# Decoder trunk on one core: the output projection with the PSUM bank as outer loop of each third, the residual added bank by bank

**Profile.** The page is one execution under the profiler, slowest core; times in us unless marked ns, Lnnn a source line. Parts: engine busy times, 40 slices in busy tenths (PEclk is TensorE's granted clock), DMA queues, the critical chain, the costliest instruction groups (busy, mean ns, idle before and its releaser), DMA issues.

```text
span 1166.4 us, 13512 instructions
## 1 busy us (share of the span) xinstructions
PE 1030.8 (88%) x4782; PEld 749.2 (64%) x4782; DVE 695.3 (60%) x1098; ACT 505.2 (43%) x722; POOL 319.5 (27%) x496
## 2 busy tenths in 40 slices
PE   7999999976998998666988966999999999997997
PEld 4555555534766767544777734887777777755885
DVE  0222222225777786754566455988888888864563
ACT  1333223224332334044222135887788888752111
POOL 0122333332739993100011122322222442210000
PEclk9999999987998999787999997999999999997999
DMA  9000000001010001727000295999999999864421
GB/s 346 27 23 22 24 23 5 5 4 19 1 38 1 1 2 55 165 73 245 37 37 19 106 340 165 348 368 370 353 356 365 358 361 379 312 254 181 166 105 55
DMA packets 72027, 178.27 MB, mean 153 GB/s; under 512 B 22563, under 2 KB 30822, under 8 KB 71942
## 3 DMA queue, kind: packets, MB, share of 16 engines
q1 hardware_dynamic: 54448, 155.14, 37.4%
q0 software_dynamic: 9776, 16.94, 4.0%
q10 hardware_dynamic: 7734, 5.31, 1.8%
HBM read 162.46 MB, written 31.07 MB: 166 GB/s over the span
## 4 chain that ended last, share of the span: by engine, by line
PE 30%; DMA 13%; DVE 6%; issue 3%; ACT 2%; POOL 0%; SPq 0%; POOLq 0%; DVEq 0%; ACTq 0%
DMA RQKV<-in_w_dram 5%; PE PS L1738 4%; PE PS L1740 4%; PE PS L1739 4%; PE PS L1993 3%; PE PS L1994 3%; PE PS L1995 3%; DMA R<-in_w_dram 3%; PE PS L1465 2%; PE PS L1466 2%; DMA R<-xf_scratch,sm 2%; PE PS L1467 2%; DMA y_scratch<-R,sm 2%; PE PS L1733 1%; PE PS L1440 1%
## 5 line engine op out<-in xcount | busy, mean ns | idle before, releaser
L422 PE MATMUL PS<-R 128*128 128x480 f32 x336 | 138.7, 567 | 0.0
L1608 POOL DMA_INDIRECT y_scratch<-R,sm x32 | 47.6, 1487 | 223.9 <-ACT R L1625 216.7
L422 PEld LDWEIGHTS PS<-R 128*128 128x128 f32 x336 | 62.9, 190 | 66.1 <-issue 66.1
L704 ACT ACTIVATE R<-PS,small 128x128 f32<-128x128 f32 (+7 forms) x64 | 47.4, 740 | 118.8 <-DVE small L722 106.8
L774 PE MATMUL PS<-RQKV 96*128 96x512 f32 (+3 forms) x192 | 76.2, 508 | 2.1 <-PEq L80 2.1
L799 PE MATMUL PS<-RQKV,R 128*128 128x128 f32 x576 | 76.8, 280 | 1.2 <-DVE R L750 1.2
L1740 PE MATMUL PS<-R_r 128*128 128x512 f32 x192 | 76.1, 397 | 0.0
L1740 PE MATMUL PS<-RQKV_r,R_r 128*128 128x512 f32 x192 | 75.2, 392 | 0.0
L799 PEld LDWEIGHTS PS<-RQKV,R 128*128 128x128 f32 x576 | 71.4, 197 | 1.6 <-issue 1.4
L185 POOL TENSOR_TENSOR R<-R,small 128x768 f32<-128x768 f32 x15 | 27.1, 1809 | 159.3 <-DVE R L373 158.8
L1465 PE MATMUL PS<-RQKV_r 128*128 128x512 f32 x128 | 53.6, 419 | 14.6 <-DVE R L1375 12.6
(11 more groups left out here) (397 smaller groups left out, 2520.5 us busy)
## 6 DMA issues: line engine op xcount, KB each, us to landing
RQKV<-in_w_dram SPq DMA_DIRECT2D x84, 512.0 KB, 7.1
R<-in_w_dram SPq DMA_DIRECT2D x44, 512.0 KB, 6.8
RQKV<-in_w_dram SPq DMA_DIRECT2D x21, 1024.0 KB, 14.6
R<-in_w_dram SPq DMA_DIRECT2D x11, 1024.0 KB, 14.8
R<-in_x_dram SPq DMA_DIRECT2D x16, 512.0 KB, 5.1
RQKV<-y_scratch SPq DMA_DIRECT2D x16, 512.0 KB, 5.7
R<-in_w_in_dram SPq DMA_DIRECT2D x8, 720.0 KB, 10.8
R<-in_w_out_dram SPq DMA_DIRECT2D x4, 1024.0 KB, 12.0
```

Of the source, the lines that this page charges most:

```text
L422: last = pe.matmul(zp[c], xT[t % 2][:, k * P:(k + 1) * P], win[:, k, c * ZC:(c + 1) * ZC], start=k == 0, stop=k == KD - 1)
```

**Timings so far.**

| | before |
|---|---|
| device time, median of 3 | 1168.07 us (1166.42 to 1169.97) |
| profiled execution, its own time | 1168.18 us |
| its span | 1166.4 us |
| PE busy | 1030.8 us (88%) |
| DVE busy | 695.3 us (60%) |
| ACT busy | 505.2 us (43%) |

**Reference program.**

```python
mix = jnp.concatenate([rms_norm(a, gm[:512]), rms_norm(g, gm[512:768]), rms_norm(s, gm[768:])], axis=-1)
h = h + mix @ w_out[i]                     # (1024 x 1024) @ (1024 x 1024), fp32
h = h + hierarchical_moe(rms_norm(h, ln2[i]), w_rg[i], b_rg[i], w_rexp[i], b_rexp[i], w1[i], w3[i], w2[i])
h = h + jax.nn.sigmoid(h @ w_pg[i] + b_pg[i]) * (p[i] @ w_ple[i])
```

**Change tried.** In each part of the output product the loop over the two banks is now outside the loop over the slices, so that a part does all its matmuls into bank 3 and then all into bank 4. Number, shapes and operands of the matmuls stay. At the end of the third part bank 3 signals a new semaphore, `dh0_psum`, and bank 4 signals `dh_psum`. The residual add is two instructions of 512 columns instead of one of 1024, each behind the semaphore of its bank; the first signals the new `dh0`, the second `dh`. TensorE waits for `dh0` ahead of bank 3 of the next tile, and for `dh` ahead of bank 4. ScalarE and everything else wait for `dh` and `dh_psum` as they did.

```diff
@@ d_dve
                 if t < NT:
-                    dve.wait_ge(s["dh_psum"], t + 1)
                     dve.wait_ge(s["dx_loaded%d" % t], 16)
-                    dve.tensor_tensor(h[:, t, :].rearrange("p (b n) -> p b n", b=2), h[:, t, :].rearrange("p (b n) -> p b n", b=2),
-                                      PS[:, 3:5, :], ALU.add).then_inc(s["dh"], 1)
+                    for b in range(2):
+                        dve.wait_ge(s[("dh0_psum", "dh_psum")[b]], t + 1)
+                        hb = h[:, t, b * 512:(b + 1) * 512]
+                        dve.tensor_tensor(hb, hb, PS[:, 3 + b, :], ALU.add).then_inc(s[("dh0", "dh")[b]], 1)
@@ d_pe
             def out_product(t, half):
 
-                for n, k in list(enumerate((2, 3, 4, 5, 6, 7, 0, 1)))[(0, 4, 6)[half]:(4, 6, 8)[half]]:
-                    if t == 0 and k < 2:
-                        pe.wait_ge(s["dw_hi"], k + 1)
-                        pe.wait_ge(s["dw_lo"], k + 1)
-                    hi, lo = [m[t % 2][:, k * P:(k + 1) * P] for m in (mixT_hi, mixT_lo)]
-                    for b in range(2):
+                order = list(enumerate((2, 3, 4, 5, 6, 7, 0, 1)))[(0, 4, 6)[half]:(4, 6, 8)[half]]
+                for b in range(2):
+                    if t >= 1 and half == 0:
+                        pe.wait_ge(s[("dh0", "dh")[b]], t)
+                    for n, k in order:
+                        if t == 0 and k < 2:
+                            pe.wait_ge(s["dw_hi"], k + 1)
+                            pe.wait_ge(s["dw_lo"], k + 1)
+                        hi, lo = [m[t % 2][:, k * P:(k + 1) * P] for m in (mixT_hi, mixT_lo)]
                         c = slice(b * 512, (b + 1) * 512)
                         pe.matmul(PS[:, 3 + b, :], hi, wout_hi[:, k, c], start=n == 0, stop=False)
                         pe.matmul(PS[:, 3 + b, :], hi, wout_lo[:, k, c], start=False, stop=False)
                         last = pe.matmul(PS[:, 3 + b, :], lo, wout_hi[:, k, c], start=False, stop=n == KD - 1)
-                if half == 2:
-                    last.then_inc(s["dh_psum"], 1)
+                    if half == 2:
+                        last.then_inc(s[("dh0_psum", "dh_psum")[b]], 1)
...
             for t in range(NT + 1):
                 if t < NT:
                     pe.wait_ge(s["dmixT"], t + 1)
-                    if t >= 1:
-                        pe.wait_ge(s["dh"], t)
                     out_product(t, 0)
```

More of the change, by code:

```diff
@@ L1134, in trunk_kernel @@
             "w_hi", "w_lo", "mixT_hi", "p_loaded", "wple_loaded", "pT_psum", "pT", "ple_psum", "ple", "wr_loaded", "const", "tok_zero", "s_tr",
-            "mix_ss", "mix_rms", "mixn", "mix_tr", "mixT", "h_psum", "h", "h_ss", "h_rms", "ln2b_loaded", "ple_stored0", "ple_stored1", "hn",
+            "mix_ss", "mix_rms", "mixn", "mix_tr", "mixT", "h0_psum", "h_psum", "h0", "h", "h_ss", "h_rms", "ln2b_loaded", "ple_stored0", "ple_stored1", "hn",
             "xf_stored0", "xf_stored1", "hn_tr", "hnT", "lg_psum", "lg", "mask", "rank_psum", "dest", "tok_stored", "tok_loaded", "tok_tr", "pT_stored",
```

**After the run.** Run time stayed within half a per cent, down by 0.41%.

| | before | after |
|---|---|---|
| device time, median of 16 | 1168.05 us (1166.42 to 1172.43) | 1164.62 us (1160.42 to 1168.98) |
| ratio after to before | | 0.9959, 95% interval 0.9945 to 0.9973 |
| span of the profiled execution | 1166.4 us | 1163.0 us |

A forecast was written before the change was run, and what follows sets the result against it. The prediction took the chain of waits between TensorE and VectorE, tile to tile through the output projection, as the bound. Its terms, 3.2 + 1.6 - 0.1 = 4.7 us, gave 1163.4 us, range 1160.8 to 1166.8 us.

The forecast's parts named there:

- A middle tile gives 0.54 us: Output projection, middle tiles: an add of 512 columns takes 0.68 us, so TensorE restarts 0.54 us earlier; six give 3.2 us.
- Finishing bank 3 earlier: Output projection, middle tiles: the product ends before VectorE is free, so an earlier end of bank 3 brings nothing.
- The first tile gives 1.6 us: First tile: VectorE waits for the product; bank 3 ends 1.36 us earlier, TensorE goes on at 552.65 instead of 554.22.
- The last tile: Last tile of the output projection: no matmul of this product follows; two adds take some 0.1 us more before the last routing.
- VectorE has room: Output projection: VectorE's own wait for the logits, 11.8 us in seven, shows room for earlier starts.
- the expert stage shifts whole: After the output projection: the expert stage starts behind the last routing, so it was expected to shift whole.
- The way to the other side: Middle tiles: busier TensorE gets its low clock in more stretches; two or three eat the gain, 1169 us; slower: chance 0.08.

**Why the prediction was right.**

The forecast was 1163.4 us, 4.7 us less than the kernel before. The median fell from 1168.05 to 1164.62 us, 3.4 us; the mean fell by 4.8 us (ratio 0.9959, interval 0.9945 to 0.9973, so 3.2 to 6.4 us). That the forecast lies within 0.1 us of the mean's 4.8 is luck at this width; what bears the forecast out are its steps, as the traces show them.

**The main cause.** TensorE and VectorE hand the work of this stage back and forth: logits, routing, residual add, next product. TensorE's next product writes the two PSUM banks that the add reads. Before, it had to wait for the whole add; now it waits for the first half of it. From the start of the add to TensorE's next matmul it was 1.37 us and is 0.84 us, in each of six tile changes; the tile went from 17.2 to 16.66 us. With the two half adds in place but TensorE waiting for the second of them, the kernel took 1168.70 us, ratio 1.0004 (0.9989 to 1.0019): no gain. The gain is TensorE's early start, and nothing else about the halves shows. The stage itself, from its first product's first matmul to the last add, says the same: 129.5 us with the whole change and 129.6 with the halves alone, but 134.6 with the order alone, 134.4 with TensorE waiting for the second half, and before the change 135.9, of which 1.64 are a stretch of low clock that only this trace of the five has after the first tile, so 134.3 without it.

**A middle tile gives 0.54 us, six give 3.2, and bank 4's add is long over before its first matmul.** Right: 0.53 us from the start of the add to TensorE's next matmul, and the second half add ended 2.4 us ahead of the first matmul into bank 4 (604.60 and 607.00). It stood on an estimate of 0.68 us for an add of 512 columns, from a line through 0.18 us for 32 and 1.22 us for 1024; measured were 0.686 us. The Trainium skill, "VectorE: DVE Perf Modes", section on the TRN2 errata, gives an fp32 `tensor_tensor` add of N columns (N + 151) / 0.96 ns, 691 ns for 512; worked out from it, an estimate, 1024 columns take 1224 ns. These traces agree within 1%, with 686 and 1220 ns for adds that read one operand from PSUM.

**Finishing bank 3 earlier brings nothing in a middle tile.** Right. There VectorE is still routing when the product ends: before, the last matmul began at 603.36 us and the add at 604.24, right behind the routing. With the new order of the matmuls alone, the add left whole, the kernel took 1169.75 us, ratio 1.0007 (0.9992 to 1.0022). With the old order and the add in halves it took 1163.96 us, ratio 0.9961 (0.9944 to 0.9977), which can't be told from the full change. The larger part of the diff, the loops turned around, is not what makes it faster.

**The first tile gives 1.6 us, since bank 3's add is done as TensorE finishes bank 4.** Right, and it is the one place where the order counts, since there no routing comes ahead of the add and VectorE waits for the product. In the kernel after, TensorE went from its last matmul at 554.30 to the next at 554.52 without a wait, where before the change it had stood from 552.65, the end of the first tile's product, until 554.22. From the end of that product to the next tile's add it was 17.09 us (552.65 to 569.74) and is 15.42 us (554.52 to 569.94): 1.67 us. With the old order and halves it was 15.98 us (552.45, by the same 0.23 us after its last matmul, to 568.43), so of the 1.67 us the halves give 1.1 and the order 0.6. That 0.6 us is read from single traces and is too small to show in the times.

**The last tile, where no product follows, costs 0.1 us.** Near, and too small to matter: from the start of the add to ScalarE's square it was 1.26 us (674.63 to 675.89) and is 1.32 us (669.90 to 671.22), 0.06 us more.

**VectorE has room, and the expert stage shifts whole.** VectorE still waits 11.7 us in seven for the logits, 11.8 before, so everything ahead of the logits moved with TensorE. That the shift arrives at the end was tested the other way round: one VectorE instruction of 0.70 us put ahead of the two adds moved them back by 0.73 us a tile, 5.1 us in seven tiles, and the kernel took 1170.41 us, ratio to the kernel before 1.0018 (1.0001 to 1.0035), 6.9 us over the changed kernel; from the two intervals I estimate 4.3 to 9.5 us. In the sum of the steps, 1.67 + 6 x 0.54 - 0.06 = 4.85 us gained in the stage stand beside 4.8 us between the means and 3.4 between the medians. That all of it arrives is borne out by this, but not shown to the last us.

**The way to the other side did not come about.** It was that a busier TensorE gets its low clock in two or three more stretches, and the time comes to 1169 us. By the price it used, 1.6 us each, one more would have left a gain, and even three give 1168.3 us and not 1169. The runs show no such tie. The granted clock in the mean of a run was 0.956 over the 35 runs of the kernel before and over the 16 of the kernel after, and 0.954 over the twelve with one more VectorE instruction ahead of the adds. After the first tile the kernel before had one tile of 18.84 us at a clock of 0.72 in part of it, the kernel after none, and the one with the added instruction had two, though TensorE waited more for the add there (12.4 us) than in the kernel after (8.0 us). What decides where such a stretch falls stays open. One such stretch made a tile 1.64 us longer, as much as three middle tiles of this change give.

**Where it could be misread.** The two profiled spans differ by 3.4 us, and the stage from the end of its first product to its last add by 6.6. Neither can be taken for the effect of the change, and that the first equals the difference of the medians is chance: 1.6 us of the 6.6 is the stretch of low clock in the trace of before, and 1.7 us of what is missing from the 3.4 had been lost before the first product of the stage, in code that both kernels share. Only many runs of each kernel tell the whole effect, and only the rows of the stage tell where it comes from.

**What to carry to other kernels.**

Where one engine reads a PSUM result of several banks and TensorE waits to write the same banks again, give each bank its own read and its own semaphore: TensorE goes on after the first bank's read, and the rest hides behind the matmuls into that bank (with the banks taking turns, three were enough here for a read of 0.69 us). The Trainium skill, "PSUM — Partial Sum Buffer", section on bank collisions, has semaphores guard PSUM by bank and quadrant of 32 partitions, or more simply by bank. What these traces show of it are matmuls into bank 3 from 604.16 us on while the add from bank 4 ran until 604.60. Ask first which engine is late when the result is finished: turning the loops so that one bank ends earlier can pay only where the reader is waiting and has a read of its own for that bank (the first tile, some 0.6 us in single traces), and pays nothing where the reader is busy with other work (the other seven).

**What the runs showed of the hardware.**

Two half adds back to back took 1.28 us together, though each took 0.686 us: the second started 0.6 us after the first, before that one had ended. So the cut cost 0.06 us over the 1.22 of the whole add, where two adds of 0.686 one behind the other would have cost 0.15.

The multiplication by 1.0 of 128 x 1024 fp32 in SBUF took 0.70 us, where 0.9 to 1.1 had been expected and the add of as many columns from PSUM took 1.22. The Trainium skill, "VectorE: DVE Perf Modes", section "The perf-mode tier table", has `tensor_scalar` on fp32 in SBUF in a mode of twice the rate of `tensor_tensor` (1227 against 2293 ns for 2048 columns). The run goes the same way: 0.694 against 1.220 us, a factor of 1.76, though the add here read one operand from PSUM.
